# The closing transposes, copies and stores of a two-block model kernel moved chunk by chunk behind its last eight weight blocks

### What is the reference?

```python
def swiglu_ffn(x, g, w_gate, w_up, w_down):
    h = rms_norm_2(x, g)
    return (jax.nn.silu(h @ w_gate) * (h @ w_up)) @ w_down

def second_block(x, ...):            # x: (1, 512, 1024), D_FF = 2816
    ...
        x = x + merged @ w_out[l]
        x = x + 0.5 * swiglu_ffn(x, ffn2_norm[l], ffn2_w_gate[l], ffn2_w_up[l], ffn2_w_down[l])
    return x
```

### What does the change do?

The last eight `dense` blocks are written out one by one on PE. After block c, PE transposes chunk c - 1 of `h` (four 128x128 transposes into PSUM bank (c - 1) % 2), and chunk 7 follows behind the last block. ACT copies each transposed chunk into one of two buffers (the place of `xn`) and issues its store of 256 KB from its own queue, in runs of 512 bytes; it does so between the high-part copies of the remaining weight blocks, which it still makes two blocks ahead. The closing loop of eight transposes and copies is gone, and SP waits for the eight stores in place of issuing one.

```diff
+        out_tok = xn
...
+        stored = [sem("stored_0"), sem("stored_1")]
...
             load_run(RUN_AT["w_out"], N_BLOCKS)
-            sp.wait_ge(sig("out_ready"), 2 * TB)
-            sp.dma_start(out.rearrange("(b p) d -> p b d", p=P), x_tok[:]).then_inc(sig("stored"), 16)
-            sp.wait_ge(sig("stored"), 16)
+            for i in range(2):
+                sp.wait_ge(stored[i], 16 * DC // 2)
...
-                pairs(act, first, blocks - 2 if first + blocks == N_BLOCKS else blocks, two)
+                pairs(act, first, blocks, two)
...
                     if g == len(sizes) and next_norm is not None:
                         ahead_of_norm(n, next_norm)
+                    elif g == len(sizes):
+                        for c in range(DC):
+                            if c + 2 < DC:
+                                split_hi(n + c + 2)
+                            if c:
+                                out_chunk(c - 1)
+                        out_chunk(DC - 1)
...
+            def out_chunk(c):
+
+                act.wait_ge(sig("out_turned"), c + 1)
+                if c >= 2:
+                    act.wait_ge(stored[c % 2], 16 * (c // 2))
+                nc.scalar.activation(out_tok[:, c % 2], ps[:, c % 2], ACT.Copy).then_inc(sig("out_ready"), 1)
+                act.wait_ge(sig("out_ready"), c + 1)
+                nc.scalar.dma_start(out.rearrange("(b p) d -> p b d", p=P)[:, :, c * P:(c + 1) * P],
+                                    out_tok[:, c % 2].rearrange("p (b f) -> p b f", b=TB)).then_inc(stored[c % 2], 16)
+
             ffn(RUN_AT["ffn2"], 2 * HIDDEN // P + D_FF // P, N_FFN2, None)
-
-            for i in range(2 * TB):
-                act.wait_ge(sig("out_turned"), i + 1)
-                nc.scalar.activation(x_tok[:, i // 2, (i % 2) * T:(i % 2 + 1) * T], ps[:, i % 4], ACT.Copy).then_inc(
-                    sig("out_ready"), 1)
...
-                        run(n, DC, lambda k: u_hi[:, b, k], lambda k: u_lo[:, b, k], sizes[g - 1])
+                        if n + DC < N_BLOCKS:
+                            run(n, DC, lambda k: u_hi[:, b, k], lambda k: u_lo[:, b, k], sizes[g - 1])
+                        else:
+                            for c in range(DC):
+                                dense(n + c, lambda k: u_hi[:, b, k], lambda k: u_lo[:, b, k], sizes[g - 1])
+                                if c:
+                                    out_turn(c - 1)
+                            out_turn(DC - 1)
...
+            def out_turn(c):
+
+                moved(N_BLOCKS - DC + c)
+                if c >= 2:
+                    pe.wait_ge(sig("out_ready"), c - 1)
+                for b in range(TB):
+                    last = turn_block(ps[:, c % 2, b * P:(b + 1) * P], h[:, c, b * P:(b + 1) * P])
+                last.then_inc(sig("out_turned"), 1)
+
             groups(FFN_GROUPS, RUN_AT["ffn2"], 2 * HIDDEN // P + D_FF // P, 2, N_FFN2)
-
-
-            moved(N_BLOCKS - 2)
-            moved(N_BLOCKS - 1)
-            for i in range(2 * TB):
-                if i >= 4:
-                    pe.wait_ge(sig("out_ready"), i - 3)
-                for q in range(4):
-                    last = turn_block(ps[:, i % 4, q * P:(q + 1) * P], h[:, i % 2 * 4 + q, i // 2 * P:(i // 2 + 1) * P])
-                last.then_inc(sig("out_turned"), 1)
```

### What does the profiler show before the change?

The page is one execution under the profiler, slowest core; times in us unless marked ns, Lnnn a source line. Parts: engine busy times, 40 slices in busy tenths (PEclk is TensorE's granted clock), DMA queues, the critical chain, the costliest instruction groups (busy, mean ns, idle before and its releaser), DMA issues.

```text
span 2633.9 us, 31972 instructions
## 1 busy us (share of the span) xinstructions
PE 2573.9 (98%) x11624; PEld 2106.8 (80%) x11624; DVE 1335.9 (51%) x1682; ACT 953.5 (36%) x1246; POOL 104.4 (4%) x90
## 2 busy tenths in 40 slices
PE   6999999999999999999999999999999998999998
PEld 5888788888877877888888888888777877888887
DVE  6444454443656555543444545445868435544343
ACT  4555543322323323342333332224453443322222
POOL 2000100000100000100002100002000000100000
PEclk8999999999999999999999999999999999999999
DMA  3111133333322222333233332333211212333333
GB/s 113 49 49 48 40 96 96 97 99 122 91 70 88 72 80 80 96 102 96 96 96 96 96 96 89 102 96 112 66 63 56 73 53 80 93 99 99 96 96 104
DMA packets 62777, 226.39 MB, mean 86 GB/s; under 512 B 6768, under 2 KB 6768, under 8 KB 62576
## 3 DMA queue, kind: packets, MB, share of 16 engines
q1 hardware_dynamic: 62704, 225.39, 27.5%
HBM read 223.26 MB, written 2.10 MB: 86 GB/s over the span
## 4 chain that ended last, share of the span: by engine, by line
PE 94%; DVE 3%; ACT 2%; issue 0%; DMA 0%; SPq 0%; ACTq 0%; DVEq 0%
PE ps L1685 54%; PE ps L1688 27%; PE ps L2162 2%; PE ps L1903 1%; PE ps L1769 1%; PE ps L1785 1%; PE ps L1730 1%; PE ps L1795 1%; PE ps L2106 1%; PE ps L1892 1%; PE ps L2132 1%; DVE w_lo L956 1%; PE ps L2004 1%; PE ps L1723 0%; PE ps L1717 0%; PE ps L1720 0%
## 5 line engine op out<-in xcount | busy, mean ns | idle before, releaser
L451 ACT ACTIVATE w_hi<-raw 128x1024 fp32r<-128x1024 f32 x417 | 442.5, 1061 | 1303.3 <-PE ps L1688 1261.6
L1685 PE MATMUL ps<-x_hi,w_hi 128*128 128x512 f32 x2064 | 820.6, 398 | 0.0
L1685 PE MATMUL ps<-x_lo,w_hi 128*128 128x512 f32 x2064 | 806.0, 391 | 0.0
L956 DVE TENSOR_TENSOR w_lo<-raw,w_hi 128x1024 fp32r<-128x1024 f32 x417 | 513.4, 1231 | 161.9 <-ACT w_hi L451 161.5
L1688 PE MATMUL ps<-x_hi,w_lo 128*128 128x512 f32 x2064 | 509.8, 389 | 0.0
L1685 PEld LDWEIGHTS ps<-x_hi,w_hi 128*128 128x128 f32 x2064 | 388.8, 188 | 84.4 <-issue 4.3
L1685 PEld LDWEIGHTS ps<-x_lo,w_hi 128*128 128x128 f32 x2064 | 388.8, 188 | 84.4 <-issue 4.3
L1688 PEld LDWEIGHTS ps<-x_hi,w_lo 128*128 128x128 f32 x2064 | 387.4, 188 | 80.5
L1685 PE MATMUL ps<-u_hi,w_hi 128*128 128x512 f32 x864 | 336.1, 389 | 0.0
L1685 PE MATMUL ps<-u_lo,w_hi 128*128 128x512 f32 x864 | 336.1, 389 | 0.0
L1074 DVE SCALAR_TENSOR_TENSOR h<-ps,h 128x512 f32 (+1 forms) x136 | 94.1, 692 | 346.7 <-PE ps L1688 345.5
(11 more groups left out here) (309 smaller groups left out, 2388.9 us busy)
## 6 DMA issues: line engine op xcount, KB each, us to landing
raw<-in_stream SPq DMA_DIRECT2D x417, 512.0 KB, 3.5
x_tok<-in_x SPq DMA_DIRECT2D x1, 2048.0 KB, 8.0
out_x<-x_tok SPq DMA_DIRECT2D x1, 2048.0 KB, 6.6
tab_ret<-in_tables_ret SPq DMA_DIRECT2D x1, 1536.0 KB, 6.7
tab_mix<-in_tables_mix SPq DMA_DIRECT2D x1, 384.0 KB, 4.0
prm<-in_params SPq DMA_DIRECT2D x1, 302.5 KB, 8.4
tab<-in_tables SPq DMA_DIRECT2D x1, 256.0 KB, 8.2
```

Source lines behind the costliest of these rows:

```text
L451: nc.scalar.activation(w_hi[:, slot(n)], raw[:, slot(n)], ACT.Copy).then_inc(hi_done, 1)
L956: nc.vector.tensor_tensor(w_lo[:, slot(n)], raw[:, slot(n)], w_hi[:, slot(n)].bitcast(F32), ALU.subtract).then_inc(lo_done, 1)
L1685: nc.tensor.matmul(ps[:, gemm_bank(n)], w_hi[:, s, k], x(k), start=(k == 0 and i == 0), stop=False)
```

### How fast was the old version?

| | us |
|---|---|
| median of 3 executions | 2638.58 |
| lowest, highest | 2636.94, 2638.81 |
| the profiled execution: time | 2635.69 |
| the profiled execution: span | 2633.9 |
| PE busy in the span | 2573.9 (98%) |
| DVE busy in the span | 1335.9 (51%) |
| ACT busy in the span | 953.5 (36%) |
| PE in the chain that ended last | 94% of the span |

### What was expected?

The prediction took TensorE to bound the end up to 2621.31 us, with a serial tail of 12.6 us behind it. Its terms, -6.3 + 3.7 = -2.6 us, led to a forecast of 2636.0 us, between 2633.8 and 2638.8.

### Faster or slower?

The edit hardly moved the run time (-0.19%).

| | before | after |
|---|---|---|
| median of 13 executions, us | 2637.15 | 2633.34 |
| lowest, highest, us | 2634.9, 2638.88 | 2627.05, 2634.49 |
| ratio after / before, 95% interval | | 0.9981 [0.9973, 0.999] |
| the profiled execution: time, us | 2635.69 | 2634.49 |
| the profiled execution: span, us | 2633.9 | 2632.7 |

The kernel became faster by 0.19%, about 5 us by the ratio (2637.15 x 0.0019 = 5.0, the interval being 2.6 to 7.1); the two medians alone differ by 3.8 us.

A forecast was written before the change was run, and what follows sets the result against it.

The forecast's parts named there:

- the five parts named: Tail before the change: last addition 0.70, first transposes 0.64, ScalarE copies 3.54, getting the store going 0.49, 2 MB store 6.6 us.
- only the last chunk's work stays in the tail: After the last matmul: only what belongs to the last chunk was to remain, with a store of 256 KB.
- The tail becomes 6.3 us shorter: After the last matmul: addition, transposes, copy, issue, 256 KB store and close sum to 6.3 us, against 12.6 before.
- the straight line through both gives 3.0 for 256 KB: Last store: 3.0 us, from a 512 KB load landing in 3.5 us and the 2 MB store in 6.6.
- 0.5 for the issue: In the new tail: issuing chunk 7's store takes about 0.5 us, added to the store's 3.0.
- the 0.49: In the old tail: 0.49 us to get the 2 MB store going, counted beside the store's 6.6.
- The copy of the last chunk: In the new tail: about 0.9 us for the copy of chunk 7, behind chunk 6's copy and issue.
- 28 add 3.2: On PE, between the last blocks' matmuls: 28 transposes add 3.2 us, as thirty-two take 3.7.
- 3.7 with the changes: On PE: the 3.2 us of transposes plus something at each of seven changes between matmul and transpose, 3.7 us.
- ScalarE and VectorE have slack: During the last blocks: a block takes PE 4.08 us, so the weights should come in time.
- The strongest way to the other side: ScalarE's waits and store issues delay weight blocks: last six blocks each about 1 us late, 6 us more, about 2642 us.
- the band within 0.2%: Whole kernel: time changes by at most 0.2%, chance 0.86; faster beyond that 0.09, slower beyond that 0.05.

### Why the prediction had the mechanism right and the gain too small

The main cause of the measured gain is the serial tail behind the last matmul of the last eight weight blocks: it fell from 12.6 to 4.97 us, because the copies and stores of six of the eight chunks now run beside PE's matmuls, and the store that the end waits for is one of 256 KB in place of 2 MB. PE pays 2.94 us for it, and 4.7 us (0.18%) stay, against 0.19% [0.10, 0.27] measured. With the chunk-by-chunk work kept but one store of 2 MB at the end, the time was that of before (ratio 0.9999 [0.999, 1.0009]); with the small stores kept but all transposes and copies behind the last block, too (0.9995 [0.9985, 1.0005]). So neither half brings the gain alone: a store can leave the tail only where its copy has left it, and a copy that left it wins almost nothing while one long store waits for the last of them. Nor does the gain come from the stages ahead of the eight blocks, where both of these kernels have the code of the change.

Point by point:

- That PE has no gap up to the last matmul and the rest is a serial tail of 12.6 us: right, and the place where the gain arose (the five parts named add up to 12.0; hand-overs and the close of the span are the other 0.6). That only the last chunk's work stays in the tail: nearly. The transposes, copy and store issue of chunk 6 stay there too, and the last copy waited for them and not for its own transposes; that cost 0.13 us against the kernel with one store of 2 MB, where no issue stands between the two copies.
- "The tail becomes 6.3 us shorter", from 12.6 to 6.3: the tail became 7.6 shorter. This is the step that failed most, and within it the store: "the straight line through both gives 3.0 for 256 KB", with 0.5 for the issue and 0.4 to close, 3.9 us; from the start of the last issue at 2629.94 to the end it was 2.76. Two terms of that sum were too large. The first is the store, 3.0 against 2.3 measured from issue to landing: the line was drawn through a load of 512 KB and a store of 2 MB, two directions, and a short store landed faster than that. The second is the 0.5 for the issue, which counts the issue twice: a landing is measured from the start of the issue, and the issue started 0.02 us after the last copy. The same holds before the change: the 0.49 that the prediction read there as time to get the store going lies on the last of the eight copies (rows below). The copy of the last chunk was put at 0.9 us; it ended 0.74 us after the last transposes, 0.60 of it the copy itself.
- "28 add 3.2", seven groups of four transposes between matmuls, 3.7 with the changes: only six stand in the way. Each costs 0.49 us (a block takes 4.57 in place of 4.08: 0.44 in the chain, and 0.05 in the matmuls behind), in sum 2.94. The seventh group stands behind the last matmul and runs while VectorE makes the last addition, which the last transposes need anyhow: PE still waited 0.35 us for it. With the six groups left out and all else kept, the eight blocks took 32.64 us, as before the change (32.66), and the kernel 2630.07 against 2637.53 us, which shows the price to be PE's own time.
- That ScalarE and VectorE have slack and weights come in time: right. PE's only wait from the eight blocks on is 0.3 us for the last addition. The strongest way to the other side, a delay of about 1 us in each of six blocks, didn't occur.
- The sum: -7.6 + 2.94 = -4.7 us in place of -6.3 + 3.7 = -2.6. Both terms were off to the same side, by 1.3 and 0.8 us. The direction and the band within 0.2% came out as the likeliest case, the band only just: 0.19%, with an interval that reaches beyond it.
- The time, 2636.0 against 2633.34: of these 2.7 us, 1.4 are the starting value, as the median of three executions (2638.58) lies that much above the median of 13 (2637.15). The other 1.2 are the gain, 3.8 by the medians in place of 2.6. Neither alone would have put the median below 2633.8.

The two rows on the issue, from the timeline before the change (start us, us, engine, line): the eight copies end at 2622.83 + 4.03 = 2626.86, and the store's issue starts 0.02 us later.

```profile
2622.83 4.03 ACT L940 ACTIVATE x_tok<-ps 128x512 f32<-128x512 f32 x8 [8.60 <-PE ps L1730]
2626.88 0.40 SPq L439 DMA_DIRECT2D out_x<-x_tok  x1
```

A store of 256 KB landed in 2.3 us and one eight times as large in only 6.6, so a good part of the short one's time doesn't go with its bytes. The Trainium skill, SBUF — State Buffer, "The DMA setup-cost knee", gives a fit of 2 us plus the bytes at 436 GB/s. By that fit, as an estimate from the page, the small store would take 2.6 us and the large one 6.8. The trace agrees with these sums within 0.3 us, 2.3 and 6.6, but not with their parts: about 1.4 us of either store don't go with the bytes, and the bytes move at some 290 and 405 GB/s. The same section advises the largest single transfer one can make where transfers are the limit. Here PE runs without a gap up to the last matmul, and the end waits for the last transfer alone: the kernel with the single large store measured 2636.85 us (the kernel before beside it 2637.53), that with eight small ones 2633.34 (2637.15).

### What carries over to other kernels?

A closing sequence of copies and one large store is worth cutting into pieces only as a whole: the copies and the stores have to move together, and then little more than the last piece's chain and one short transfer stay. Price what moves onto the busy engine by the groups that really stand between its other work: a last group that runs while the engine would wait for another one anyhow costs it nothing. Look from where a landing time is counted, here from the start of the issue, before the issue gets a term of its own. Where a profile's span moves less than expected, measure the changed stretch from its own start, for two executions can reach that start some microseconds apart.

### What did the runs show of the hardware?

The load and the two stores don't lie on one line. The line through the stores (256 KB in 2.3 us, 2 MB in 6.6) gives 2.9 us at 512 KB, an estimate from these two; the loads of 512 KB took 3.5. What makes the load longer was not tried. The store of 2 MB in runs of 4 KB and the last stores of 256 KB in runs of 512 bytes, in the DMA views from 2622 and from 2627 to 2634 us (GB/s in 40 slices of 0.3 and of 0.175 us), before and after:

```profile
GB/s 0 0 0 55 0 0 0 0 0 0 0 0 0 0 0 0 0 0 0 300 369 410 423 423 369 410 410 382 423 423 382 410 423 423 410 382 219 0 0 0
```

```profile
GB/s 0 0 0 0 0 0 0 0 0 0 0 0 0 0 0 35 278 293 284 301 260 47 190 293 293 287 290 147 0 0 0 0 0 0 0 0 0 0 0 0
```

The long store moves its bytes in about 5.2 us, some 405 GB/s, a short one in about 0.9 us, some 290. What is left is the same for both, 6.6 - 5.2 = 1.4 and 2.3 - 0.9 = 1.4 us. At the rate of the long store the 256 KB would take 0.65 us, an estimate, so the lower rate costs about 0.25 us here. The length of the runs, the size of the store and the queue that issues it changed together, so which of them sets the lower rate was not tried.
